# Modulation accumulators joined in pairs across partition halves before their transposes, biases as columns

## What was changed

Two accumulators of one pair, the two of a piece or those of two neighbouring single pieces, are put into one tile of 128 partitions before they are transposed. VectorE copies the lower half of one and the upper half of the other across the partition halves into `across`, and the lower half of the first accumulator over that of the second; GpSimd adds the two tiles. One set of four transposes then serves two accumulators, and one reduction over 64 values writes both. The biases are loaded once as 96 rows, transposed once into columns and added behind the reduction; the first step is now a plain multiply, and the per-piece loads of the bias go. Rates and pauses of the steps are set anew.

```diff
-        brow = small("brow", [128, 512])
+        across = small("across", [128, 512])
+        bcol = small("bcol", [128, 96])
...
+        brows = at("brows", oSG + 512, [96, 128])
...
-        ADA_RATE |= dict.fromkeys(("wo", "nkc", "nvc", "nq", "nk", "nv", "gq", "mlq", "dfq"), 0.45)
-        ADA_RATE |= dict.fromkeys(("gkv", "mlc", "dfk", "dfv"), 1.25)
-        ADA_RATE |= dict.fromkeys(("p0", "p1", "p2", "p3", "o0", "o1"), 0.4)
-        ADA_RATE |= dict.fromkeys(("fg", "fu", "wd"), 0.4)
-        ADA_RATE |= dict.fromkeys(("o2", "o3", "fg0"), 0.0)
+        ADA_RATE |= dict.fromkeys(("wo", "nkc", "nvc", "nq", "nk", "nv", "gq", "mlq"), 0.5)
+        ADA_RATE |= dict.fromkeys(("gkv",), 1.0)
+        ADA_RATE |= dict.fromkeys(("mlc", "dfk", "dfv"), 1.25)
+        ADA_RATE |= dict.fromkeys(("dfq",), 0.75)
+        ADA_RATE |= dict.fromkeys(("p1", "p2", "p3", "o0", "o1"), 0.46)
+        ADA_RATE |= dict.fromkeys(("fg", "fu", "wd"), 0.42)
+        ADA_RATE |= dict.fromkeys(("p0", "o2", "o3", "fg0"), 0.0)
...
-        N_TWO, ADA_PAUSE = 64, 0.4
+        N_TWO, ADA_PAUSE, ADA_PAUSE_ONE = 64, 0.75, 1.0
...
-                        if x == 14 and len(pieces[p][1]) == 2:
-                            rate -= ADA_PAUSE
+                        if x == 14 and (p < 8 or p % 2):
+                            rate -= ADA_PAUSE if p < 8 else ADA_PAUSE_ONE
...
+        pairs = [[(p, 0), (p, 1)] for p in range(8)] + [[(p, 0), (p + 1, 0)] for p in range(8, len(pieces), 2)]
...
-            def ada_bias():
...
-                    eng.dma_start(brow[0:1, :], I["b_ada_2"][0:1, pieces[p][0]:pieces[p][0] + 512]) \
-                        .then_inc(*M.inc(S("brow_in"), "brow", p, by=16))
+            def fold():
+                for f, pair in enumerate(pairs):
+                    yield from until(ada_beat[pair[1][0]] + 1)
+                    W.wait_ge("across", f, 2)
+                    eng.tensor_tensor(acc[:, 1, :], acc[:, 1, :], across[:, :], ALU.add) \
+                        .then_inc(*M.inc(S("folds"), "fold", f))
...
-                            ins = stt(a, raw[:, l % NRAW, k, :], c, brow[:, :], ALU.mult, ALU.add)
+                            ins = ts(a, raw[:, l % NRAW, k, :], c, None, ALU.mult)
...
+                    for h in range(2):
+                        q, m = pairs[f][h]
+                        W.wait_ge("ada", q, 15, m)
+                        eng.tensor_copy(across[64 * h:64 * h + 64, :], acc[64 - 64 * h:128 - 64 * h, h, :]) \
+                            .then_inc(*M.inc(S("across"), "across", f, h))
+                    W.wait_ge("across", f, 1)
+                    eng.tensor_copy(acc[0:64, 1, :], acc[0:64, 0, :]).then_inc(*M.inc(S("across"), "across", f, 2))
...
+                if r0 == r1:
...
+                    eng.tensor_reduce(dst.rearrange("p (h q) -> p q h", h=2), sums, AX, ALU.add) \
+                        .then_inc(*M.inc(S("mod_sum"), "mods", f))
+                    W.wait_ge("mods", f)
+                    tt(dst, dst, bcol[:, col:col + 8], ALU.add).then_inc(*M.inc(S("mod"), "mod", r0, n))
...
-            def ada_sum(p):
-                yield from until(ada_beat[p] + 3)
...
-                    for q in range(4):
-                        ins = tr(ps[:, q * 128:(q + 1) * 128], acc[:, slots[p][m], q * 128:(q + 1) * 128])
...
+            def ada_sum(f):
+                yield from until(ada_beat[pairs[f][1][0]] + 4)
...
+                W.wait_ge("fold", f)
+                ps = take(("ada_sum", f), ("mods", f), beat[0] + 1)
+                for q in range(4):
+                    ins = tr(ps[:, q * 128:(q + 1) * 128], acc[:, 1, q * 128:(q + 1) * 128])
+                ins.then_inc(*M.inc(S("side"), "ada_sum", f))
```

More of the change, by code:

```diff
@@ L520, in program @@
         slots = [(0, 1) if len(rows) == 2 else (p % 2,) for p, (_, rows, _) in enumerate(pieces)]
-        def slots_before(p):
-            return [max(q for q in range(p) if m in slots[q]) for m in slots[p] if any(m in slots[q] for q in range(p))]
+        pairs = [[(p, 0), (p, 1)] for p in range(8)] + [[(p, 0), (p + 1, 0)] for p in range(8, len(pieces), 2)]
+        pair_of_piece = {p: f for f, pair in enumerate(pairs) for p, _ in pair}
         def sub_done(i):
@@ L584, in program @@
         B["h2"] = E["o3"], E["o3"] + 2
-        B["gT"] = [ada_beat[11] + 8, ada_beat[23] + 8]
+        B["gT"] = [ada_beat[11] + 9, ada_beat[23] + 9]
         B["gta"] = B["ot"][7] + 2
@@ L621, in load_small @@
                     eng.dma_start(prow[r:r + n, :], src).then_inc(*M.inc(S("prow_in"), "prow", r, by=16))
+                eng.dma_start(brows[:, :], I["b_ada_2"][0].rearrange("(r c) -> r c", c=128)) \
+                    .then_inc(*M.inc(S("brows_in"), "brows", by=16))
                 eng.dma_start(relb[:, :], I["rel_bias"]).then_inc(*M.inc(S("rel_in"), "relb", by=16))
@@ L669, in start @@
             def start():
-                eng.memset(brow[:, :], 0.0).then_inc(*M.inc(S("zeros"), "zero_brow"))
                 eng.memset(ident[:, :], 0.0).then_inc(*M.inc(S("zeros"), "zero_ident"))
@@ L893, in pool @@
             chains = [start(), na_table(), band_table(), ln_rows("ln_b", B["ln_b"], 1, "sgu_ln_g", "sgu_ln_b"),
-                      ln_rows("ln_d", B["ln_d"], 3, "conv_ln_g", "conv_ln_b"), tables(), attention1(), residual(),
-                      context(), norm1(), gqa(), mla1(), out2(), gates(), norm2(), final(), na_bias(), diff(),
-                      ada_bias()]
+                      ln_rows("ln_d", B["ln_d"], 3, "conv_ln_g", "conv_ln_b"), tables(), attention1(), residual(), fold(),
+                      context(), norm1(), gqa(), mla1(), out2(), gates(), norm2(), final(), na_bias(), diff()]
             for i in range(NSUB + 2):
@@ L1378, in ada @@
                     W.wait_ge("silc")
-                    W.wait_ge("brow", p)
-                    for q in slots_before(p):
-                        W.wait_ge("ada_sum", q)
+                    if pair_of_piece[p]:
+                        W.wait_ge("across", pair_of_piece[p] - 1, 2)
+                        if 1 in slots[p]:
+                            W.wait_ge("ada_sum", pair_of_piece[p] - 1)
                     if p == 0:
@@ L1393, in ada @@
                 M.value["raw_free", l] = M.value["ada", p, x + 1, two - 1]
[L1395 to L1403, removed]
+                f = pair_of_piece[p]
@@ new lines, in ada @@
+                if x == 14 and p == pairs[f][1][0]:
+                    if f:
+                        W.wait_ge("fold", f - 1)
+                    for h in range(2):
[5 more added lines that the diff above has]
+                    eng.tensor_copy(acc[0:64, 1, :], acc[0:64, 0, :]).then_inc(*M.inc(S("across"), "across", f, 2))
@@ new lines, in ada_end @@
+            def ada_end(f):
+                yield from until(sum_beat[f] + 1)
+                (p, _), (p1, m1) = pairs[f]
+                col, (r0, r1, n) = pieces[p][0] // 128, (pieces[p][1][0], pieces[p1][1][m1], pieces[p][2])
+                W.wait_ge("ada_sum", f)
+                sums = side("ada_sum", f)[:, :].rearrange("p (q h t) -> p q h t", q=4, h=2)
+                if r0 == r1:
+                    dst = mod[:, r0, 4 * n:4 * n + 8]
+                    eng.tensor_reduce(dst.rearrange("p (h q) -> p q h", h=2), sums, AX, ALU.add) \
+                        .then_inc(*M.inc(S("mod_sum"), "mods", f))
+                    W.wait_ge("mods", f)
+                    tt(dst, dst, bcol[:, col:col + 8], ALU.add).then_inc(*M.inc(S("mod"), "mod", r0, n))
+                    M.value["mod", r0, n + 1] = M.value["mod", r0, n]
+                else:
+                    eng.tensor_reduce(mod[:, r0:r1 + 1:r1 - r0, 4 * n:4 * n + 4].rearrange("p h q -> p q h"), sums, AX,
+                                      ALU.add).then_inc(*M.inc(S("mod_sum"), "mods", f))
+                    W.wait_ge("mods", f)
+                    for r in (r0, r1):
+                        dst = mod[:, r, 4 * n:4 * n + 4]
+                        tt(dst, dst, bcol[:, col:col + 4], ALU.add).then_inc(*M.inc(S("mod"), "mod", r, n))
@@ L1502, in small_start @@
                 W.wait_ge("parT")
+                eng.tensor_copy(bcol[:, :], side("parT")[:, 128:224]).then_inc(*M.inc(S("par"), "bcol"))
                 eng.tensor_copy(par[:, 0:NPR], side("parT")[:, 0:NPR]).then_inc(*M.inc(S("par"), "par"))
@@ L2054, in dve @@
                       hidden(), final(),
-                      *[ada_end(p) for p in range(len(pieces))]]
+                      *[ada_end(f) for f in range(len(pairs))]]
             for i in range(NSUB + 2):
@@ L2142, in small_start @@
                 W.wait_ge("prow", rows_of[-1][0])
+                W.wait_ge("brows")
+                tr(ps[:, 128:224], brows[:, :])
                 tr(ps[:, 0:NPR], prow[0:NPR, :]).then_inc(*M.inc(S("side"), "parT"))
@@ L2431, in gates @@
                     tr(ps[0:16, 0:128], mod[:, row, :]).then_inc(*M.inc(S("side"), "gT", r))
-            def ada_sum(p):
-                yield from until(ada_beat[p] + 3)
```

(13 more changed lines are left out.)

## The computation

```python
silu_c = jax.nn.silu(c)            # one row of 2048
silu_cc = jax.nn.silu(c_ctx)       # another
mod = (silu_c @ w_ada[l] + b_ada[l])[:, None, :]
mod_c = silu_cc @ w_ada[l] + b_ada[l]
sh_a, sc_a, gt_a, sh_f, sc_f, gt_f = jnp.split(mod, 6, axis=-1)
csh_a, csc_a, cgt_a, csh_f, csc_f, cgt_f = jnp.split(mod_c, 6, axis=-1)
h = rms_norm(x, g_attn[l]) * (1.0 + sc_a) + sh_a
hc = rms_norm(xc, g_attn[l]) * (1.0 + csc_a) + csh_a
...
x = x + gt_a * o_l
h = rms_norm(x, g_ffn[l]) * (1.0 + sc_f) + sh_f
x = x + gt_f * swiglu(h, ffn_wg[l], ffn_wu[l], ffn_wd[l])
```

## Where the time went without the edit

| what | us |
|---|---|
| median of three runs | 2441.11 |
| profiled execution, its time | 2443.22 |
| its span in the trace | 2441.3 |
| TensorE busy (99% of the span) | 2420.4 |
| VectorE busy (73%) | 1775.6 |
| ScalarE busy (46%) | 1119.5 |
| GpSimd busy (4%) | 103.3 |
| the 480 later steps of the modulation on VectorE | 344.1 |
| the 32 reductions into `mod`, mean of one | 0.685 |

### Profiler output for the unedited kernel

How to read it: one execution, slowest core, us unless ns; L and a number is a source line. 1 busy time by engine, 2 the same in 40 slices (tenths; PEclk the granted TensorE clock), 3 DMA queues, 4 the chain that set the end, 5 groups by cost and what they waited for, 6 DMA issues and landing times.

```text
span 2441.3 us, 28906 instructions
## 1 busy us (share of the span) xinstructions
PE 2420.4 (99%) x11249; PEld 1994.2 (82%) x11249; DVE 1775.6 (73%) x2361; ACT 1119.5 (46%) x1475; POOL 103.3 (4%) x140
## 2 busy tenths in 40 slices
PE   9999999999999999999999999999999999999998
PEld 7888888888888888888888888677888888888886
DVE  5688868888888888788878857667777655555555
ACT  5344444444455554455743343645544433444443
POOL 2000000000000000000011000002000000000000
PEclk9999999999999999999999999999999999999999
DMA  8888766666687668877986746455888766666663
GB/s 300 255 268 270 239 218 195 190 190 191 194 266 261 212 214 293 295 247 256 305 271 191 243 149 220 143 158 179 278 263 260 250 207 192 196 186 192 191 191 121
DMA packets 277060, 545.41 MB, mean 223 GB/s; under 512 B 18375, under 2 KB 23677, under 8 KB 275388
## 3 DMA queue, kind: packets, MB, share of 16 engines
q1 hardware_dynamic: 270476, 515.11, 66.7%
q0 software_dynamic: 6160, 26.36, 3.5%
q10 hardware_dynamic: 288, 2.10, 0.3%
HBM read 537.30 MB, written 9.35 MB: 224 GB/s over the span
## 4 chain that ended last, share of the span: by engine, by line
PE 96%; DVE 2%; issue 1%; ACT 1%; DMA 1%; SPq 0%; POOL 0%; ACTq 0%; POOLq 0%; DVEq 0%
PE pb L2096 92%; PE pb L2100 3%; DVE wlo L1370 0%; DMA ctn<-in_ctx 0%; DVE acc L1391 0%; DMA raw<-in_w_in 0%; ACT whi L914 0%; DVE x L1722 0%; DVE gn L1963 0%; DVE sm L1894 0%; ACT ctn L1101 0%; DVE fl L1951 0%; DVE acc L1388 0%; ACT gn L1068 0%; DVE x L1725 0%
## 5 line engine op out<-in xcount | busy, mean ns | idle before, releaser
L914 ACT ACTIVATE whi<-raw 128x1024 fp32r<-128x1024 f32 (+1 forms) x791 | 828.3, 1049 | 1137.2 <-PE pb L2096 1059.8
L1370 DVE TENSOR_TENSOR wlo<-raw,whi 128x1024 fp32r<-128x1024 f32 (+1 forms) x791 | 957.3, 1217 | 453.2 <-ACT whi L914 450.8
L2096 PE MATMUL pb<-whi,xh 128*128 128x512 f32 (+1 forms) x1184 | 465.4, 393 | 1.9 <-DVE xl L1497 1.9
L2096 PE MATMUL pb<-whi,xl 128*128 128x512 f32 (+1 forms) x1184 | 458.7, 387 | 0.0
L2096 PE MATMUL pb<-wlo,xh 128*128 128x512 f32 (+1 forms) x1184 | 458.1, 387 | 0.0
L1391 DVE SCALAR_TENSOR_TENSOR acc<-raw,silc,acc 128x512 f32<-128x512 f32 x480 | 344.1, 747 | 10.3 <-DMA raw<-in_w_ada 5.1
L2096 PE MATMUL pb<-whi,fh 128*128 128x512 f32 x704 | 277.0, 393 | 1.4 <-DVE fl L1951 1.4
L2096 PE MATMUL pb<-whi,fl 128*128 128x512 f32 x704 | 274.6, 390 | 0.0
L2096 PE MATMUL pb<-wlo,fh 128*128 128x512 f32 x704 | 274.3, 390 | 0.0
L2096 PEld LDWEIGHTS pb<-whi,xh 128*128 128x128 f32 x1184 | 222.7, 188 | 47.3 <-DVE wlo L1370 2.6
L2096 PEld LDWEIGHTS pb<-whi,xl 128*128 128x128 f32 x1184 | 222.4, 188 | 46.0
(11 more groups left out here) (418 smaller groups left out, 2787.9 us busy)
## 6 DMA issues: line engine op xcount, KB each, us to landing
raw<-in_w_in SPq DMA_DIRECT2D x375, 512.0 KB, 4.6
raw<-in_w_ada SPq DMA_DIRECT2D x192, 512.0 KB, 4.8
raw<-in_ffn_wg SPq DMA_DIRECT2D x88, 512.0 KB, 4.4
raw<-in_ffn_wu SPq DMA_DIRECT2D x88, 512.0 KB, 4.4
raw<-in_ffn_wd SPq DMA_DIRECT2D x88, 512.0 KB, 3.8
raw<-in_w_branch SPq DMA_DIRECT2D x64, 512.0 KB, 4.0
raw<-in_w_out SPq DMA_DIRECT2D x64, 512.0 KB, 4.5
scr_band<-scr_row POOLq DMA_DIRECT2D x1, 3072.0 KB, 13.3
```

The source lines that it names most:

```text
L914: return eng.activation(dst, src, ACT.Copy)
L1370: tt(wlo[:, u, a:b, 0:n], raw[:, l % NRAW, a:b, 0:n], f32(whi[:, u, a:b, 0:n]), ALU.subtract) \
L2096: return eng.matmul(dst, l, r, start=start, stop=stop)
```

## Timing with the edit

The edit hardly moved the run time (-0.22%).

The kernel after takes 2436.11 us (median of 13 runs, 2434.28 to 2437.12), the kernel before 2441.19 us (13 runs, 2439.52 to 2442.94). The ratio is 0.9978 with a 95% interval of 0.9971 to 0.9985: 5.1 us, or 0.22%, faster.

What follows compares the result with a forecast made beforehand. TensorE was taken to bound the kernel: transposes from 14.1 to 7.0 us, about 0.11 back for the biases, net -7.0, with VectorE's work off the path and the spread at 0. Likeliest 2434.2 us, 2430.0 to 2440.0 for 8 in 10.

Steps and rivals of the forecast that it cites:

- TensorE's own time for 64 transposes: On TensorE, accumulators' transposes fall from 128 to 64: 14.1 us before, 7.0 after; net -7.0 us with the biases' transpose.
- TensorE bounds the kernel: From 80 to 1040 us TensorE is busy for all 960 us, over the span 99%; only its work or waits move the end.
- with three beats (some 8 us) until their transposes: GpSimd gets sixteen adds in place of sixteen-plus DMA issues, each with some 8 us before its pair's transposes.
- with splits made several beats ahead, off the path: VectorE's added work, about +20 us of 1776, stays off the path; 170 us are free in the first long stretch.
- way to the other side: Longer chain or denser steps around the attention make TensorE wait about 0.9 us at each of sixteen pairs: 14 us, 2448 us.
- The term for the steps spread otherwise: Steps spread otherwise keep their number; their effect on TensorE's few bubbles was put at 0, give or take 3 us.
- VectorE's extra work: On VectorE, 48 half-height copies (33 us) and 24 tiny adds, less 16 reductions (11 us) and first steps' second operand: about +20 us.

## Looking back

### Why the prediction was right, and where its steps missed

**The main cause of the outcome is TensorE's own time for 64 transposes.** The prediction priced a set of four at 0.44 us and a set of eight at 0.88 and forecast 7.0 us less, 2434.2 us. Measured are 2436.11 us, 5.1 less. When the kernel after issues each set of transposes twice, with all else unchanged, it takes 2442.67 us, 6.6 us more: the gain is gone with the term. In the traces a set of four takes 0.44 us in both kernels. The step that TensorE bounds the kernel, so that its own work moves the end, held.

**The steps "with three beats (some 8 us) until their transposes" for GpSimd's adds and "with splits made several beats ahead, off the path" for VectorE failed at one of sixteen pairs.** There the transposes waited 3.02 us for GpSimd's add, the next multiply 0.34 us more for a split of VectorE, and TensorE then ran at the lower clock (granted 0.57 over 4 us), together about 5.2 us. The wait that ended last was the one for VectorE: the chain of waits runs there through VectorE's steps, copies and split, and through nothing of GpSimd. The prediction's way to the other side had named this kind of wait, but as 0.9 us at each of sixteen pairs; in fact it is one wait, in a stage where GpSimd is busy with adds of the residual (9.46 of the 10 us before it). With those adds cut to one column each, the wait vanished and the kernel took 2430.63 us, 5.5 us less. Those adds delay the pair twice: they stand ahead of its add in GpSimd's order, and they slow VectorE's copies from 0.42 to 1.40 us while they run, and its split comes late with them. Moving the pair's add to VectorE ends only the first, and it did not help: 2437.95 us, with TensorE waiting 3.48 us for a split.

That VectorE and GpSimd slow each other agrees with the Trainium skill, "SBUF — State Buffer", section "Who interferes with whom": a VectorE instruction with two SBUF inputs, against one of GpSimd that reads SBUF, or one in a two-port mode, which a copy can enter, shares a port pair with GpSimd, and whoever starts first holds it for its whole instruction, while a VectorE instruction with at most one SBUF input outside those modes does not contend. The rows here bear it out: beside GpSimd's adds two steps with two SBUF inputs take 3.47 us in place of 1.53 and a copy 1.40 in place of 0.42, and the product with a PSUM operand is not stretched (0.67 us).

**The term for the steps spread otherwise, "at 0, give or take 3 us", was mis-sized, within its margin.** Put alone into the kernel before, the new rates and pauses took it to 2439.00 us, 2.3 us less; there the granted clock in the attention no longer falls to 0.78 and 0.88. The pairs alone, with the old rates, took 2441.64 us and gained nothing, because GpSimd's add then stood ahead of the residual's load: TensorE waited 5.84 us in one place and lost 8.9 us there with the lower clock behind it. With that add on VectorE the same kernel took 2437.24 us. So the rates also decide on which side of the residual's work the pair falls, and the gain needed both: the kernel after is 6.6 us slower with its transposes doubled and 5.5 us slower with the old rates.

**VectorE's extra work was over-priced, and nearly off the path elsewhere.** The prediction had about +20 us, with copies at up to 0.7 us; measured are +13.6 us, with copies of 0.42 us and a first step of 0.48 in place of 0.745. One other wait of TensorE for a split grew, near 1159 us, to 1.33 us; before, the longest such wait was 0.6 us. The biases as columns were not tried alone.

Put together: 7.0 less for the transposes, 2.3 less for the spread and 5.2 back at the fourteenth pair make 4.1 us less, where 5.1 were measured (3.7 to 7.1 by the interval of the ratio). The terms need not add up exactly, as the spread was measured without the pairs; the profiled executions show 1.0 us more of waiting for splits near 1159 us and 0.9 us less in the first 14 us, and the remaining 1 us was not taken apart. That the time came within 2 us of the forecast is in part luck: two errors cancelled in part, a gain of the spread that was set to zero, and a loss that was not foreseen.

### What to carry to other kernels

Where one engine is busy 99% of the time, count its own instructions first: putting 64 small transposes of 0.11 us each back cost 6.6 of their 7.0 us. Then look for the one stage where a helper engine is already loaded, since an average such as GpSimd's 4% hides it: ask what stands before and behind the new instruction in that engine's order, and which of another engine's instructions are slowed while that engine runs. When two waits end close together, look which ended last: here it was VectorE's split, and taking the other wait away did not help. A short wait of TensorE can cost more than its length, when the clock falls behind it: here 3.4 us of waiting cost 5.2.

### What the runs showed of the hardware

- A wait of 3.02 us, and 0.34 more behind a set of transposes, was followed by multiplies 0.43 us apart until 1668, at a granted clock that averaged 0.57 over 4 us. With the transposes issued twice, the wait was 3.02 us as well and the clock stayed at 1.00, in an execution of 2439.91 us where the median is 2442.67: from 1665.40 to 1670.23 us pass 4.83 us for two steps and a set of eight, which take 1.34 at full pace. So the same wait cost about 3.5 us or about 5.2.
- The length of a wait did not decide alone. After 1.55 us in one run and 1.33 us in another the clock stayed at 1.00; after 1.96 us it averaged 0.57 over the next 4 us, and after two waits of 0.47 and 1.11 us within 3 us it averaged 0.57 over the 8 us from 1575. What decides it is not shown.
- An fp32 add of the two 128 x 512 tiles of a pair took GpSimd 1.28 us at best and 2.77 in the median (up to 3.41), and VectorE, with the add moved there, 0.69 us in the median (up to 1.67). VectorE's copy of 64 x 512 went from 0.42 to 1.40 us beside the residual's adds. Each of the three slow copies ended 0.28 us after an add of GpSimd had ended (1656.52, 1657.96 and 1659.39 us, against 1656.24, 1657.68 and 1659.11).
